# Moving the attention exponentials ahead of other ScalarE work around the last query block

### What is the reference?

```python
def _causal_attention(q, k, v):
    T = q.shape[1]
    scale = 1.0 / float(np.sqrt(q.shape[-1]))
    bounds = [(0, N_META)] + [(s, min(s + ATTN_BLOCK, T)) for s in range(N_META, T, ATTN_BLOCK)]
    outs = []
    for s, e in bounds:
        sc = jnp.einsum('bqhd,bkhd->bhqk', q[:, s:e], k[:, :e],
                        preferred_element_type=jnp.float32) * scale
        causal = jnp.arange(e)[None, :] <= jnp.arange(s, e)[:, None]
        sc = jnp.where(causal[None, None], sc, -jnp.inf)
        probs = jax.nn.softmax(sc, axis=-1).astype(v.dtype)
        outs.append(jnp.einsum('bhqk,bkhd->bqhd', probs, v[:, :e]))
    return jnp.concatenate(outs, axis=1)
```

### Which lines change?

The order of ScalarE's instructions between two steps is written anew. Before, when the next step is block 8, ScalarE did sp of this step, then exp of head 0, then in the next step the copies of head 0, exp of head 1, and the copies of head 1. After, it does exp of head 0, sp, exp of head 1, and then all copies. Everywhere else the order stays exp head 0, exp head 1, sp. The orders of TensorE and VectorE, the buffers and the waits of each instruction stay as they are.

```diff
+        def sp_first(t):
+
+            return late(t + 1) or t + 1 == NS
+
         pe_n, act_n, dve_n = ["S0_0", "S0_1"], ["exp0_0", "exp0_1"], []
...
-                act_n += [f"tc{t}_{e}_{q}" for q, _ in groups(i) if by_act(e, q)] + ([f"exp{t}_1"] if e == 0 and late(t) else [])
+                act_n += [f"tc{t}_{e}_{q}" for q, _ in groups(i) if by_act(e, q)]
...
-            if late(t + 1):
-                act_n += [f"sp{t}", f"exp{t + 1}_0"]
-            else:
-                act_n += [f"exp{t + 1}_{e}" for e in range(2)] + [f"sp{t}"] if t + 1 < NS else [f"sp{t}"]
+            act_n += ([f"exp{t + 1}_0"] if t + 1 < NS else []) + ([f"sp{t}"] if sp_first(t) else []) + ([f"exp{t + 1}_1"] if t + 1 < NS else []) + ([] if sp_first(t) else [f"sp{t}"])
...
-                        if e == 0 and late(t):
-                            exponent(t, 1)
-                    if late(t + 1):
-                        spread_out(t)
-                        exponent(t + 1, 0)
-                        continue
                     if t + 1 < NS:
                         exponent(t + 1, 0)
+                    if sp_first(t):
+                        spread_out(t)
+                    if t + 1 < NS:
                         exponent(t + 1, 1)
-                    spread_out(t)
+                    if not sp_first(t):
+                        spread_out(t)
```

### What did one profiled run look like?

How to read it: one execution, slowest core, us unless ns; L and a number is a source line. 1 busy time by engine, 2 the same in 40 slices (tenths; PEclk the granted TensorE clock), 3 DMA queues, 4 the chain that set the end, 5 groups by cost and what they waited for, 6 DMA issues and landing times. The chain is left out here.

```text
span 4033.5 us, 67363 instructions
## 1 busy us (share of the span) xinstructions
PE 3790.2 (94%) x28247; PEld 3464.9 (86%) x28247; DVE 2052.8 (51%) x2437; ACT 1068.1 (26%) x1505; POOL 951.3 (24%) x466
## 2 busy tenths in 40 slices
PE   6998999999998999999988899999999899999998
PEld 5566988886998999999975679898879899999997
DVE  2254447565555545445623544584655554544445
ACT  4255124223104111111132530441220321112123
POOL 4000420000442333333300014000014243333331
PEclk9999999999999999999998999999999999999999
DMA  4421245422411111111224213453333011111111
GB/s 109 118 60 37 74 148 177 134 66 77 139 46 32 48 43 48 43 48 43 53 50 121 54 35 113 152 174 95 77 112 96 28 48 44 46 48 43 48 42 53
DMA packets 362487, 304.66 MB, mean 76 GB/s; under 512 B 101403, under 2 KB 314615, under 8 KB 362215
## 3 DMA queue, kind: packets, MB, share of 16 engines
q1 hardware_dynamic: 341960, 248.82, 22.1%
q10 hardware_dynamic: 20255, 51.78, 3.5%
HBM read 218.55 MB, written 82.00 MB: 75 GB/s over the span
## 5 line engine op out<-in xcount | busy, mean ns | idle before, releaser
L243 POOL TENSOR_TENSOR w_hi<-w_raw,consts 128x1024 fp32r<-128x1024 f32 (+1 forms) x204 | 365.8, 1793 | 2617.3 <-PE psum L199 1606.9
L199 PE MATMUL psum<-h_hi,w_hi 128*128 128x348 f32 x3600 | 778.8, 325 | 29.0 <-ACT lat_sq L720 10.8
L199 PE MATMUL psum<-h_lo,w_hi 128*128 128x348 f32 x3600 | 770.7, 322 | 0.0
L199 PE MATMUL psum<-h_hi,w_lo 128*128 128x348 f32 x3600 | 769.1, 322 | 0.0
L199 PEld LDWEIGHTS psum<-h_hi,w_hi 128*128 128x128 f32 x3600 | 610.7, 190 | 37.1 <-ACT lat_sq L720 12.5
L199 PEld LDWEIGHTS psum<-h_lo,w_hi 128*128 128x128 f32 x3600 | 612.9, 189 | 0.0
L199 PEld LDWEIGHTS psum<-h_hi,w_lo 128*128 128x128 f32 x3600 | 607.9, 189 | 0.0
L245 POOL TENSOR_TENSOR w_lo<-w_raw,w_hi 128x1024 fp32r<-128x1024 f32 (+1 forms) x204 | 495.6, 2429 | 16.0
L2576 DVE SCALAR_TENSOR_TENSOR cv_g<-up_g,cw,cv_g 128x1044 f32<-128x1044 f32 x44 | 141.7, 3221 | 302.2 <-ACT cv_g L2448 302.2
L2558 DVE TENSOR_TENSOR acc<-acc,psum 128x1044 f32<-128x1044 f32 x176 | 217.7, 1237 | 142.6 <-PE psum L199 142.3
L199 PE MATMUL psum<-f_hi,w_hi 128*128 128x348 f32 x1056 | 227.9, 324 | 21.0 <-DVE acc L2558 21.0
(11 more groups left out here) (304 smaller groups left out, 5685.3 us busy)
## 6 DMA issues: line engine op xcount, KB each, us to landing
w_raw<-in_w_up SPq DMA_DIRECT2D x88, 512.0 KB
w_raw<-in_w_in SPq DMA_DIRECT2D x68, 512.0 KB
w_raw<-in_w_down SPq DMA_DIRECT2D x44, 512.0 KB
gate_scratch<-gst ACTq DMA_DIRECT2D x32, 522.0 KB, 2.9
gbuf<-gate_scratch SPq DMA_DIRECT2D x32, 522.0 KB, 3.7
prep_scratch<-prep ACTq DMA_DIRECT2D x8, 2080.0 KB
pc<-prep_scratch SPq DMA_DIRECT2D x20, 832.0 KB, 4.5
rkv_scratch<-mixed_p ACTq DMA_DIRECT2D x24, 522.0 KB, 4.1
```

The costliest lines, as they stand in the source:

```text
L199: last = nc.tensor.matmul(bank[:, n, :], w(k), x(k)[:, nrange(n)], start=(k == 0 and q == 0), stop=(k == kt - 1 and q == 2))
L243: nc.gpsimd.tensor_tensor(w_hi[s][:, 0:width], w_raw[s][:, 0:width], consts[:, 4:5].broadcast_to([P, width]), ALU.mult).then_inc(hi_done.s ...
```

### How fast was the old version?

| what | value |
|---|---|
| median of three runs | 4035.3 us (4031.54 to 4039.64) |
| profiled execution, own time | 4035.3 us |
| profiled execution, span | 4033.5 us |
| mean granted TensorE clock | 0.978 |
| TensorE busy | 3790.2 us, 94% of the span |
| VectorE busy | 2052.8 us, 51% |
| ScalarE busy | 1068.1 us, 26% |

### What happened to the run time?

Slower: a run takes 0.72% more time than it did.

The changed kernel took 4065.36 us (median of four runs, 4061.74 to 4067.64) against 4036.95 us for the kernel before (four runs, 4031.54 to 4039.64): a ratio of 1.0072, with a 95% interval of 1.0056 to 1.0088. It is slower by about 28 us. Run again later beside other kernels it took 4067.79 us against 4031.23, a ratio of 1.0093 (1.0076 to 1.0110), about 37 us.

What follows compares the result with a forecast made beforehand. TensorE was taken to set the pace in attention, each step waiting on short ScalarE and VectorE hand-offs. Delays of 8 x (1.4 + 1.2) = 21 us, less perhaps 1 or 2, gave 4055 us, range 4046 to 4064.

Steps and rivals of the forecast that it cites:

- The head-1 scores of block 8 start about 1.4 us later: At block 8, once per head pair, the 1.13 us exponential pushes the spread copy to about 251.8, delaying these scores 1.4 us.
- The earlier first exponential buys nothing: At block 8, head 0's transposes stand behind the delayed head-1 scores, so starting the first exponential earlier gains nothing.
- The head-1 transposes start 1.2 us later: At block 8, the copy behind the second exponential starts 2.35 us late, moving head 1's transposes from 256.01 to near 257.2.
- The delays sum to 21 us: Over 8 occasions at block 8, 8 x (1.4 + 1.2) = 21 us, less perhaps 1 or 2 us taken up by later waits.
- TensorE at the lower clock: In some of the stretches around block 8, TensorE's lower clock could add or hide a few us.
- The strongest other way: Later waits swallow the second delay, 1.14 us idle takes most of the first: about 4041 us; same 0.07, faster 0.02.

Runs made afterwards that it cites:

- the control: The kernel before with dummy matmuls at block 8, 3 ahead of the head-1 scores and 4 ahead of the head-1 transposes: 4018.04 us against 4032.73, ratio 0.9963.

### Why the prediction had the direction and missed the size

The change made the kernel slower, 4036.95 to 4065.36 us (ratio 1.0072, interval 1.0056 to 1.0088). The main cause has two parts of about equal size in the attention phases. Putting the exponentials ahead of short copies delays TensorE once per head pair, at block 8, the one query block with 1040 key columns: 8 times in two layers. And the longer standstill ahead of that block's scores of head 1, 2.26 us instead of 0.76, is followed by half clock on 6 of these occasions. On the other two, at the start of a phase, TensorE is at half clock in both kernels. In the phases, which grew from 404.5 to 439.3 us, the order alone accounts for 18.2 us and the clock for the other 16.6 of 34.8. The split comes from two kernels in which TensorE did dummy matmuls in these waits, so that its granted clock was 0.97 in both: with the new order the phases took 409.1 us, with the old one 390.8. These two, and a third with the first exponential alone moved and the waits filled, are meant by "at like clock" below. The dummies themselves cost next to nothing: with them a head pair of the old order took 47.14 us, and without them the one pair that stayed at full clock took 47.20.

Step by step:

- *The head-1 scores of block 8 start about 1.4 us later, because the spread copy (ScalarE's 0.27 us copy for which VectorE and then TensorE wait) stands behind an exponential of 1.13 us.* Right: they start 1.50 us later. With this half of the change alone, at like clock, a head pair took 1.49 us more (48.63 against 47.14 us).
- *The earlier first exponential buys nothing, since head 0's transposes stand behind the scores.* Right: the half that moves it alone cost 27.8 us (4060.5 against 4032.7), and at like clock the 1.49 us that it added to a pair are the whole delay of the scores, with nothing returned.
- *The head-1 transposes start 1.2 us later, because the copy of the first transposed blocks waits behind the second exponential.* Right in kind, somewhat large. At like clock a head pair took 49.56 us with the whole change and 48.63 us with its first half, which leaves 0.93 us for the second. Alone this half cost 14.4 us (4047.2 against 4032.7), part of it clock.
- *The delays sum to 21 us and little of it is taken up later.* Right: 18.2 us in the phases, 22.0 us in whole times (4040.0 against 4018.0), both at like clock.
- *TensorE at the lower clock could add or hide a few us.* This is the step that failed: the term was mis-sized. It was left at a few us without a sum, and it added 16.6 us in the phases. With it the kernel passed the upper end of the range, 4064 us, by 1.4 us, and in the second measurement, 36.6 us over the kernel before, the miss is plainer. The trace of the kernel before already had the sign: its 36 output matmuls of block 8 took 3.63 us in one pair and 1.95 in another, so TensorE fell to half clock there in some pairs and not in others, and a pair took 50.26 us with such a stretch and 47.20 without. Without any change of order, dummies in the waits of the old kernel made it 14.7 us faster.
- *The strongest other way, in which later waits and the 1.14 us of idle ahead of the head-1 transposes take up the delays, for 4041 us.* It did not happen. That idle was indeed used up in the changed kernel, where these transposes follow without a wait, but it had been counted already in the 1.2 us.

By how much the whole time passed the range is partly chance. Outside attention two executions of the changed kernel differed by 13.6 us (3633.6 and 3620.0), so that 28.4 and 36.6 us stand for the same 34.8 in the phases.

The clock share is not proportional to the waits. Moving the first exponential alone cost 27.4 us in the phases, of which 10.5 are the order's (401.3 against 390.8 with dummies) and 16.9 the clock's, as much as in the whole change. Moving the second alone, with a standstill of 2.52 us later in the block, cost 11.9 us and left the granted clock at 0.92 and 0.91, where it had been 0.92 and 0.93. TensorE fell to half clock around this standstill too, but only for 3 to 7 us in each pair after a phase's first, against 10 to 14 us when the first exponential was moved and 0 to 7 us in the kernel before. So the standstill ahead of the scores costs most of the clock. Why the place matters that much stays open; it was not tried with waits of other lengths.

The Trainium skill, TensorE: Matmul & The Clock Gate, section "HAM oscillation — how this bites in real kernels", tells of waits for DMA between groups of matmuls, about 3 to 5 us long, after which TensorE starts again at the low clock. The changed kernel agrees in kind, with 0.86 as it is and 0.97 with the waits filled; its waits are for ScalarE and VectorE, and shorter.

### What carries over to other kernels?

When an instruction order is changed on a helper engine, look for the short instruction that another engine waits for, and keep long ones from standing ahead of it: 1.1 us of exponential in front of a 0.27 us copy was passed on in full, as 1.5 us a head pair. Then look at TensorE's clock around the wait that grows; if matmuls of one shape already take twice as long there in some iterations, a longer wait may cost as much again in clock as in waiting, and a few dummy matmuls in the wait may be worth as much as the order: here they gave back 30.2 us in the phases of the changed kernel and 13.7 in those of the old one, where the order was worth 18.2. Judge such a change by the phase as well as by the whole time, since code that nobody touched can move by as much.

### What did the runs show of the hardware that was not expected?

- About 1.5 us more of standstill, 2.26 instead of 0.76 us, was followed by at least 11 us at half clock (granted 0.50 in that stretch, 1.00 in the one before), where the same scores after the shorter wait ran at full clock. It was so in six of six head pairs that came to this wait at full clock: the scores took 2.99 to 3.94 us, against 2.06.
- Dummy matmuls made a kernel faster: 7 of them per head pair, 28 in each attention phase (56 in the count of the trace, 1520 against 1464), took the phases from 404.5 to 390.8 us.
- Code that was the same became slower when only dummy matmuls in the attention phases ahead of it were added. With the first exponential moved, the time from the end of attention to the end of the kernel was 1661.0 us without dummies and 1684.4 with them, and in the control with other dummies it was 1656.8. At four turns of a loop TensorE stood still for 2.4 to 2.8 us and ran at half clock after that, where the control stood still for under 1 us. The trace names no releaser, and the cause was not tested.
